# Per-layer embedding products moved to the routing gap, gate products in three rounded parts, the expert ring's third load held back

**Trace summary.** The page is one execution under the profiler, slowest core; times in us unless marked ns, Lnnn a source line. Parts: engine busy times, 40 slices in busy tenths (PEclk is TensorE's granted clock), DMA queues, the critical chain, the costliest instruction groups (busy, mean ns, idle before and its releaser), DMA issues.

```text
span 1361.0 us, 14253 instructions
## 1 busy us (share of the span) xinstructions
PE 1157.9 (85%) x5492; PEld 646.5 (48%) x5492; DVE 488.0 (36%) x981; ACT 347.7 (26%) x761; POOL 207.5 (15%) x273
## 2 busy tenths in 40 slices
PE   6999888996599788869999989899938997878796
PEld 4887556554333233324478865565523332322342
DVE  6335636434412111105442554472343121111243
ACT  4235545300011111113232454460000111111221
POOL 4004420101111111000120242201011111100001
PEclk8999998997699999889999999999958999989998
DMA  8210003314699999974041100215086999999601
GB/s 253 82 66 1 1 1 124 155 62 167 261 413 419 420 422 420 422 285 182 1 155 55 67 1 1 83 42 201 31 347 248 420 420 421 421 421 408 227 0 77
DMA packets 66796, 279.09 MB, mean 205 GB/s; under 512 B 16944, under 2 KB 17968, under 8 KB 41904
## 3 DMA queue, kind: packets, MB, share of 16 engines
q1 hardware_dynamic: 57520, 261.48, 47.8%
q0 software_dynamic: 9216, 16.80, 3.3%
HBM read 271.95 MB, written 23.07 MB: 217 GB/s over the span
## 4 chain that ended last, share of the span: by engine, by line
PE 61%; DMA 18%; DVE 9%; ACT 5%; SPq 4%; issue 2%; POOL 0%; DVEq 0%; POOLq 0%; ACTq 0%
DMA low<-in_w_up 13%; PE bank L1755 10%; PE bank L1709 8%; PE bank L1853 8%; PE bank L1537 6%; PE bank L1513 4%; PE bank L1772 3%; PE bank L1550 3%; PE bank L1501 3%; PE bank L1561 3%; DMA high<-in_w_up 2%; PE bank L1631 2%; SPq L452 2%; PE bank L1623 2%; SPq L448 2%
## 5 line engine op out<-in xcount | busy, mean ns | idle before, releaser
L1315 DVE TENSOR_TENSOR high<-high,bank 128x256 f32<-128x256 f32 x32 | 19.3, 605 | 268.3 <-ACT high L911 268.3
L1853 PE MATMUL bank<-high,low 128*128 128x512 f32 x256 | 111.7, 593 | 2.8 <-DVE low L1051 2.8
L1709 PE MATMUL bank<-low,high 128*128 128x512 f32 x256 | 112.9, 595 | 0.0
L1755 PE MATMUL bank<-low,high 128*64 128x512 f32 x384 | 95.4, 654 | 17.5 <-DMA low<-in_w_up 17.5
L1772 PE MATMUL bank<-low,high 128*64 128x512 f32 x352 | 80.4, 598 | 12.0 <-ACT high L913 12.0
L1755 PE MATMUL bank<-low 128*64 128x512 f32 x320 | 77.2, 639 | 15.0 <-DMA low<-in_w_up 15.0
L911 ACT ACTIVATE high<-bank 128x256 f32<-128x256 f32 x32 | 12.3, 383 | 300.1 <-PE bank L1755 300.1
L623 POOL TENSOR_TENSOR low<-low 128x128 f32<-128x128 f32 (+3 forms) x64 | 65.6, 1043 | 134.6 <-DVE low L1142 134.6
L1853 PEld LDWEIGHTS bank<-high,low 128*128 128x128 f32 x256 | 47.9, 190 | 59.7 <-issue 56.4
L1709 PEld LDWEIGHTS bank<-low,high 128*128 128x128 f32 x256 | 47.6, 190 | 54.9 <-issue 54.9
L650 POOL DMA_INDIRECT low<-x_rows,tok_i x32 | 32.8, 1026 | 243.4 <-PE bank L1745 207.1
(11 more groups left out here) (252 smaller groups left out, 2072.6 us busy)
## 6 DMA issues: line engine op xcount, KB each, us to landing
low<-in_w_gate SPq DMA_DIRECT2D x22, 2048.0 KB, 29.5
low<-in_w_up SPq DMA_DIRECT2D x22, 2048.0 KB, 35.1
low<-in_w_down SPq DMA_DIRECT2D x22, 2048.0 KB, 34.4
high<-in_w_gate SPq DMA_DIRECT2D x10, 2048.0 KB, 26.5
high<-in_w_up SPq DMA_DIRECT2D x10, 2048.0 KB, 32.2
high<-in_w_down SPq DMA_DIRECT2D x10, 2048.0 KB, 32.8
low<-in_w_in SPq DMA_DIRECT2D x6, 2048.0 KB, 12.9
low<-in_w_out SPq DMA_DIRECT2D x2, 4096.0 KB, 12.8
```

The lines of the kernel that those rows point to most:

```text
L1709: last = pe.matmul(ps(2 * (k % 2) + kind), oT[kind][:, m, t * P:(t + 1) * P], w_o[:, c, half * HALF:(half + 1) * HALF], start=(m == 0), st ...
L1755: last = pe.matmul(ps(2 + b, lo=SLOT * e, hi=SLOT * (e + 1)), xgT[b][:, c, SLOT * e:SLOT * (e + 1)], w_gu[2 * slot + e][:, :, c], start=(c ...
L1853: last = pe.matmul(ps(6 + k % 2), xT[:, c, t * P:(t + 1) * P], w_g[:, c, cols], start=(c == 0), stop=(c == DC - 1))
```

**Starting point.**

- median of 3 runs: 1362.87 us (1358.86 to 1363.16)
- profiled execution, its own time: 1362.76 us
- profiled execution, span: 1361.0 us
- TensorE busy: 1157.9 us (85%)
- VectorE / ScalarE / GpSimd busy: 488.0 / 347.7 / 207.5 us
- DMA, mean over the span: 205 GB/s
- chain that ended last: PE / DMA / DVE: 61% / 18% / 9%

**Reference program.**

```python
def hier_moe(x, ...):          # router: group top-1, then expert top-2 inside the group
    for e in range(N_EXPERTS): # 32 experts, D_EXPERT = 256
        hid = jax.nn.silu(t @ w_gate[e]) * (t @ w_up[e])
        y = y + combine[:, e:e + 1] * (hid @ w_down[e])

for i in range(DEPTH):         # 2 layers
    ...
    h = h + mixed @ w_out[i]
    h = h + hier_moe(rmsnorm(h, g_moe[i]), ...)
    gate = sigmoid(rmsnorm(h, g_ple[i]) @ w_pg[i])   # 512x1024 @ 1024x1024
    h = h + gate * (p[i] @ w_pe[i])                  # 512x256 @ 256x1024
return rmsnorm(h, g_final)
```

**Modification.**

- The loads of `w_pe` and `p`, the turning of `p` and the eight embedding products go from behind the last pair to the output projection and the routing. The result `emb_new` is stored to DRAM (`emb_rows`) and read back into `emb` behind the experts.
- The load of pair 2 waits until the first two gathers have landed and `emb_rows` is stored; `emb_new` and `w_e` lie in the same buffer as that pair's weights.
- The gate and up weights of the last pair come in two halves, by contraction chunks, each with a signal of its own.
- Each fp32 gate product becomes three products of rounded (fp32r) operands. ScalarE makes the high parts of weights and rows, VectorE the low parts; the norm's gain is multiplied into the weights instead of the rows.
- The semaphores of the overflow loop are merged (not shown).

```diff
+    emb_rows = nc.dram_tensor("emb_rows", [S, D], fp32, kind="Internal").ap()
...
-    w_e = cut(LATENT + DC * D, PC, D)
-    p_tok = cut(LATENT + (DC + PC) * D, NT, PE_IN)
-    pT = cut(LATENT + (DC + PC) * D, PC, S)
+    w_e = cut(ARENA, PC, D)
+    p_tok = cut(ARENA + PC * D, NT, PE_IN)
+    pT = cut(ARENA + (PC + 1) * D, PC, S)
+    emb_new = cut(ARENA + (PC + 2) * D, NT, D)
+    assert ARENA + (PC + 2) * D <= ARENA + W_UP
...
+    g_hi = rounded("g_hi", ARENA + DC * SBW, DC, D)
+    g_lo = rounded("g_lo", LATENT, DC, D)
...
+                sp.dma_start(w_e, io["w_pe"].rearrange("l (p c) n -> l p c n", c=PC)[L]).then_inc(w_e_in.sem, 16)
+                sp.dma_start(p_tok, io["p"].rearrange("l b (t p) n -> (l b) p t n", p=P)[L]).then_inc(w_e_in.sem, 16)
...
-                for n in range(1, RING):
-                    load_gate_up(n, n)
-                    load_down(n, n)
+                load_gate_up(1, 1)
+                load_down(1, 1)
+                emb_v = emb_rows.rearrange("(t p) d -> t p d", p=P)
+                for t in range(NT):
+                    sp.wait_ge(emb_out.sem, emb_out.at(L, 2 * (t + 1)))
+                    sp.dma_start(emb_v[t], emb_new[:, t]).then_inc(emb_stored.sem, 16)
+                for b in range(2):
+                    sp.wait_ge(x_got[b].sem, x_got[b].at(L, 16))
+                sp.wait_ge(emb_stored.sem, emb_stored.at(L, 16 * NT))
+                load_gate_up(2, 2)
+                load_down(2, 2)
...
-                for n in range(PAIRS // 6 * 6 + RING, PAIRS):
-                    sp.wait_ge(gu_done.sem, gu_done.at(L, n - RING + 1))
-                    load_gate_up(n, n % RING)
-                    sp.wait_ge(dn_done.sem, dn_done.at(L, n - RING + 1))
-                    load_down(n, n % RING)
+                sp.wait_ge(gu_done.sem, gu_done.at(L, PAIRS - RING))
+                for k in range(2):
+                    for j, of in enumerate((gate_v, up_v)):
+                        cols = slice(k * DC // 2 * DE, (k + 1) * DC // 2 * DE)
+                        to = slice((j * DC + k * DC // 2) * DE, (j * DC + (k + 1) * DC // 2) * DE)
+                        sp.dma_start(w_pair[LAST][:, :, to], of[L * PAIRS + PAIRS - 1][:, :, cols]).then_inc(last_in[k].sem, 16)
+                sp.wait_ge(dn_done.sem, dn_done.at(L, PAIRS - RING))
+                load_down(PAIRS - 1, LAST)
                 sp.wait_ge(dn_done.sem, dn_done.at(L, PAIRS - 2))
-                sp.dma_start(w_e, io["w_pe"].rearrange("l (p c) n -> l p c n", c=PC)[L]).then_inc(w_e_in.sem, 16)
-                sp.dma_start(p_tok, io["p"].rearrange("l b (t p) n -> (l b) p t n", p=P)[L]).then_inc(w_e_in.sem, 16)
...
                 for t in range(NT):
                     if t == NT - 1:
+                        sp.dma_start(emb[:, 0], emb_v[0]).then_inc(emb_in[0].sem, 16)
                         sp.wait_ge(h_moe.sem, h_moe.at(L, 1))
                     sp.dma_start(back[t % 3], y_rows.rearrange("(a t p) d -> t p a d", a=2, p=P)[t]).then_inc(back_in[t].sem, 16)
+                for t in range(1, NT):
+                    sp.dma_start(emb[:, t], emb_v[t]).then_inc(emb_in[t].sem, 16)
...
+                act.wait_ge(p_flip.sem, p_flip.at(L, PC))
+                for j in range(PC):
+                    act.activation(pT[:, j], ps(6 + j), ACT.Copy).then_inc(pT_ready.sem, 1)
+                def emb_evict(k):
+                    act.wait_ge(emb_done.sem, emb_done.at(L, k + 1))
+                    act.activation(emb_new[:, k // 2, (k % 2) * HALF:(k % 2 + 1) * HALF], ps(k % 4), ACT.Copy).then_inc(emb_out.sem, 1)
                 for t in range(NT):
                     mean_square(1, t, wo_out, 2 * (t + 1))
+                for k in range(4):
+                    emb_evict(k)
                 act.wait_ge(e_in.sem, e_in.at(L, 1))
...
+                def gate_high(half, c):
+                    if c == 0:
+                        act.wait_ge(w_g_in[half].sem, w_g_in[half].at(L, 16))
+                    cols = slice(half * HALF, (half + 1) * HALF)
+                    act.activation(g_hi[:, c, cols], w_g[:, c, cols], ACT.Copy,
+                                   scale=g_norm[:, 2, L, c:c + 1]).then_inc(g_hi_ready.sem, 1)
+                def ple_high(t):
+                    act.wait_ge(flipped.sem, flipped.at(L, NT + t + 1))
+                    for g in range(2):
+                        act.activation(x_hi[:, 4 * g:4 * g + 4, t * P:(t + 1) * P],
+                                       ps(2 * (t % 2) + g).rearrange("p (a b) -> p a b", a=4), ACT.Copy).then_inc(ple_hi.sem, 1)
+                for c in range(DC):
+                    gate_high(0, c)
...
-                for k in range(2 * NT):
-                    if k == 0:
-                        act.wait_ge(x_over.sem, x_over.at(L, 1))
-                    act.wait_ge(emb_done.sem, emb_done.at(L, k + 1))
-                    act.activation(emb[:, k // 2, (k % 2) * HALF:(k % 2 + 1) * HALF], ps(4 + k % 2), ACT.Copy).then_inc(emb_out.sem, 1)
-                    if k == 3 or k == 6:
-                        mean_square(2, k // 3 - 1, h_moe, k // 3)
-                for t in range(2, NT):
-                    mean_square(2, t, h_moe, t + 1)
+                act.wait_ge(x_over.sem, x_over.at(L, 1))
+                for c in range(DC):
+                    gate_high(1, c)
+                mean_square(2, 0, h_moe, 1)
+                mean_square(2, 1, h_moe, 2)
+                ple_high(0)
+                mean_square(2, 2, h_moe, 3)
+                mean_square(2, 3, h_moe, 4)
...
+                def gate_low(half, c):
+                    dve.wait_ge(g_hi_ready.sem, g_hi_ready.at(L, half * DC + c + 1))
+                    cols = slice(half * HALF, (half + 1) * HALF)
+                    dve.scalar_tensor_tensor(g_lo[:, c, cols], w_g[:, c, cols], g_norm[:, 2, L, c:c + 1], g_hi[:, c, cols].bitcast(fp32),
+                                             ALU.mult, ALU.subtract).then_inc(g_lo_ready.sem, 1)
+                def ple_split(t):
+                    for g in range(2):
+                        dve.wait_ge(ple_hi.sem, ple_hi.at(L, 2 * t + g + 1))
+                        at = (slice(None), slice(4 * g, 4 * g + 4), slice(t * P, (t + 1) * P))
+                        dve.tensor_tensor(x_lo[at], ps(2 * (t % 2) + g).rearrange("p (a b) -> p a b", a=4), x_hi[at].bitcast(fp32),
+                                          ALU.subtract).then_inc(ple_lo.sem, 1)
+                for c in range(DC):
+                    gate_low(0, c)
...
-                    dve.wait_ge(emb_out.sem, emb_out.at(L, k + 1))
+                    dve.wait_ge(emb_in[k // 2].sem, emb_in[k // 2].at(L, 16))
...
+                gate_low(1, 0)
+                gate_low(1, 1)
                 combine(0)
+                for c in range(2, 5):
+                    gate_low(1, c)
                 scaled(2, 0)
                 combine(1)
-                turned(2, 0, 0)
+                ple_split(0)
+                for c in range(5, DC):
+                    gate_low(1, c)
                 scaled(2, 1)
                 combine(2)
                 scaled(2, 2)
                 combine(3)
-                turned(2, 1, 2)
+                ple_split(1)
...
+                    if k == 1:
+                        pe.wait_ge(w_e_in.sem, w_e_in.at(L, 2 * 16))
+                        for j in range(PC):
+                            for v in range(NT):
+                                last = pe.transpose(ps(6 + j, P, off=v * P), p_tok[:, v, j:PE_IN:PC], ident[:])
+                            last.then_inc(p_flip.sem, 1)
                     if half == 0 and t:
+                        if t == 1:
+                            pe.wait_ge(pT_ready.sem, pT_ready.at(L, PC))
                         if t >= 2:
                             pe.wait_ge(xT_ready.sem, xT_ready.at(L, 2 * (t - 1)))
                         turn_tile(1, t - 1, 6)
...
+                def embeddings(k):
+                    t, cols = k // 2, slice((k % 2) * HALF, (k % 2 + 1) * HALF)
+                    if k < 4:
+                        pe.wait_ge(wo_out.sem, wo_out.at(L, 2 * NT - 1 + k // 2))
+                    else:
+                        pe.wait_ge(emb_out.sem, emb_out.at(L, k - 3))
+                    for j in range(PC):
+                        last = pe.matmul(ps(k % 4), pT[:, j, t * P:(t + 1) * P], w_e[:, j, cols], start=(j == 0), stop=(j == PC - 1))
+                    last.then_inc(emb_done.sem, 1)
+                for k in range(3):
+                    embeddings(k)
                 pe.wait_ge(xT_ready.sem, xT_ready.at(L, 2 * (NT - 1)))
                 turn_tile(1, NT - 1, 6)
+                embeddings(3)
                 route(NT - 1)
+                embeddings(4)
+                embeddings(5)
                 pe.wait_ge(memb_ready.sem, memb_ready.at(L, 1))
                 for t in range(NT + 1):
                         last = pe.matmul(ps(5, NE, off=t * NE), before_b[:] if k == t else ones_b[:], memb_b[:, k],
```

(100 more changed lines are left out.)

14 lines of the change are left out of this document (5 added, 9 removed).

**Forecast.** The DMA queue was taken to bound the expert stage, TensorE the gate stage. Terms: 11.3 + 3.5 + 3 + 1 + 1 - 1.2 = 18.6 us a layer, 37 for two, less 3: 34 us, so 1329 us, range 1314 to 1345.

**Outcome.** Run time went down by 1.1%.

| | before | after |
|---|---|---|
| median | 1361.98 us (4 runs, 1358.86 to 1363.16) | 1346.93 us (4 runs, 1344.91 to 1350.9) |
| ratio | | 0.9893, 95% interval 0.988 to 0.9905 |
| profiled execution, span | 1361.0 us | 1346.2 us |
| TensorE busy | 1157.9 us | 1135.2 us |
| VectorE / ScalarE busy | 488.0 / 347.7 us | 508.8 / 375.3 us |

The kernel is 15 us faster. 34 us were forecast (1329 us, range 1314 to 1345), so the sign was right and the size was less than half.

What follows compares the result with a forecast made beforehand.

Steps and rivals of the forecast that it cites:

- the hand-over to the next layer: Between the two layers: 3 us of the summed saving would be given back by the first layer's passing to the next.
- turning `p`: Output projection: turning `p` inside it would cost 1.2 us a layer.
- the gate products: Gate stage: three rounded products at 0.681 us replace one fp32 at 0.858; over 64 products, 11.3 us a layer saved.
- the last pair's halves: End of expert stage: when the last weights land, half the gate and up products remain; about 3.5 us a layer saved.
- the third pair's load: Expert stage: held back, it cuts the first gather from 8.4 to about 4 us; stream starts some 3 us sooner.
- The lower clock: Gate stage: TensorE would enter the gate products with a lower clock once the embedding products are gone; no separate size given.
- The embedding products: Tail: 7.4 us of products leave, but they filled a hole needed for combining and norms; 1 us a layer counted.
- The other 1 us: Ahead of the gate weights: 1.5 MB less to transfer would save 1 us a layer.
- The premise: Expert stage: the DMA queue sets the end; from the first gate and up products' end the chain ends in weight transfers.

Runs made afterwards that it cites:

- the filler: The changed kernel plus 90 small identity matmuls ahead of the first tile's turning and 12 behind it, results unused, to keep TensorE busy; 1348.93 us.

**Why the prediction was wrong.**

It had the sign right and forecast 34 us where 15 came. Two of its errors went the other way and kept the miss smaller: the 3 us taken off for the hand-over to the next layer were not lost, and turning `p` cost 0.9 us a layer instead of 1.2. For both layers together the gate products fell 15.0 us short of their forecast, the last pair's halves 5.4 and the third pair's load at least 4.6. These figures come from separate runs and stages and do not add up exactly to the 19 us missing. The steps in turn:

**The gate products (forecast 11.3 us a layer, the step that failed).** Three rounded products were to replace one fp32 product, at 0.681 instead of 0.858 us. The rate was right: 72 of them take 16.35 us, 0.227 each. But the gain of one product was multiplied by all 64 of the layer, as if TensorE set the pace of the whole stage, and the splitting was put at nothing, as lying mostly under the wait for the rows. TensorE sets the pace from the second of four tiles on. **The main cause of the small gain is that the second tile's products start later than before, counted from the landing of the expert rows: 29.0 us after it instead of 25.3 in the second layer, 29.0 instead of 25.8 in the first.** TensorE stands 2.4 us there, because ScalarE, which works through its instructions one behind the other, had the mean squares of the third and fourth tile, a table load of 1.28 us and the first sigmoid ahead of the high part of the second tile. With nothing changed but ScalarE's order (each tile's split ahead of the next mean squares) the second tile started 25.8 us after the landing, in both layers, and the kernel took 1338.09 us instead of 1346.93, with 60.5 us from the landing to the end of the gate products in the second layer where the changed kernel has 65.4 and the one before 68.3. With the gate products alone put back to fp32 it took 1354.56 us: the rounded products are worth 7.6 us in all, not 22.6.

The second layer's account closes. Of the 11.3 us forecast, 2.8 belong to the 16 products of the first tile, which end ahead of the wait (16 x 0.177); 3.7 go with the later start; 1.9 go because the 24 products behind the wait took 7.38 us instead of 5.46. That leaves 2.9 us, by which the way from the landing to the end of the gate products got shorter.

ScalarE is not short of time there: between 1268 and 1300 us it stands idle 20.7 us, waiting for VectorE to combine the tiles. The fourth tile is combined 24.0 us after the landing where it was 20.7 before, and VectorE's row of work now holds, ahead of it, six low parts of gate weights (two times 2.0 us) and 1.9 us of waiting for ScalarE's high part of the first tile. Whether moving those weight splits ahead of the landing would help was not tried. With ScalarE's new order the next thing in line is its first sigmoid, which must clear the bank that the second tile writes into; TensorE waits 1.2 us for it in the second layer.

The Trainium skill, page "ScalarE: Activation LUTs", section "What ACT_TABLE_LOAD costs", gives some 1283 ns for the load itself; the trace's 1.28 us agrees. The page adds a drain of about 1380 ns, and nothing of that size stands ahead of the load or between it and the sigmoid here (the mean square ends at 1294.07, the load runs from 1294.08 to 1295.36, the sigmoid starts at 1295.38). So the measured 1.28 us is what counts here.

**The lower clock (forecast in words, at no price of its own).** With the embedding products gone TensorE idles 20.6 us ahead of the first tile and enters at a granted clock of 0.5, the 1.2 GHz level. The Trainium skill, page "TensorE: Matmul & The Clock Gate", section "What's actually happening", describes it the same way, as a clock that is low by default and released by activity; the 0.5 here after the idle time agrees. With fp32 gate products in the changed kernel the first 16 matmuls took 8.71 us, against 7.13 before: 1.6 us. That is real, but it was not what held the change back: with TensorE kept busy through the gap the first tile ran at the full granted clock and the kernel took 1348.93 us, as much as without; its wait for the second tile grew from 2.4 to 4.6 us. With ScalarE's new order and the filler together the wait for the first sigmoid grew from 1.2 to 2.6 us.

**The embedding products (forecast 1 us a layer from their leaving).** The forecast that they filled a hole was right: the fp32 kernel with them moved needed 69.4 us from the rows' landing to the end of the gate products, before it was 68.3. (Of the 16.0 us of embedding products in the second layer 6.4 stood behind the landing, near the forecast's 7.4.) The other 1 us, for 1.5 MB less ahead of the gate weights, had nothing to win: in the gate stage of neither layer did TensorE wait for gate weights in the kernel before. In the gap around the routing they cost nothing either. Turning `p` takes 0.9 us inside the output projection, but with TensorE busy in the gap the routing products of a tile take 1.72 us instead of 3.64, and from the last products of the output projection to the first gather's issue the first layer takes 26.3 us instead of 29.1. Over the whole way from the first layer's seventh gate product to the second layer's first gather nothing is left of that: 336.0 us before, 336.1 after. The gap is 2.3 us shorter there too, but the way from the first rounded products to the end of the output projection takes 2.4 us more, of which turning `p` explains 0.9; the rest stays open.

**The third pair's load (forecast 3 us a layer).** The first gather did get quicker, 8.5 to 5.8 us in the first layer, and the first products ended 3.5 us sooner, 2.0 of them counted from the gather's issue. The step from there failed: the fourth pair's load is issued sooner, but it queues behind the held-back third one, which fills the 12 us in which the DMA engines moved 46 GB/s before and now move 419. With the last pair's weights in whole transfers the last of them landed 237.7 us after the first gather's issue in the first layer and 236.9 in the second; before it was 237.8 and 238.3. This term gained nothing in one layer and 1.4 us in the other, and without the wait for the gathers the two expert stages were 2.2 to 3.4 us shorter together. The premise was too wide as well: the chain of the kernel before ends in TensorE's products until 1101 us and only then in weight transfers, not from the first products on.

**The last pair in halves (forecast 3.5 us a layer).** The products ended 4.7 and 2.0 us sooner than with whole transfers, about the forecast. Behind them 2.8 and 2.3 us were lost: the scatter took 6.13 and 4.50 us instead of 3.31 and 3.55. With whole transfers the kernel took 1348.1 us; the halves are worth 1.6 us by these stages and 1.2 by the medians, less than the runs spread. Why the scatter is slower is not shown. That the load of the gate weights is still landing at that time would fit, but the kernel before, with whole transfers too, took 4.7 and 6.23 us for it.

**The hand-over (forecast 3 us lost).** None were lost: from the first layer's seventh gate product to the end of the next layer's first products it is 31.8 us in both kernels.

What stays open: whether ScalarE's order also keeps the clock up behind the second wait. 24 products there took 7.37 and 7.38 us in the changed kernel and 5.73 with the new order. But among kernels with the old order they took 7.30 and 7.36 with TensorE kept busy in the gap, and 5.74 to 5.78 with the third load not held back or with the last weights in whole transfers. So of the 8.8 us between the medians, 6.4 are the earlier start of the second tile in two layers, and the rest may be chance.

**What to carry to other kernels.**

A cheaper product saves time only for those tiles whose start TensorE itself sets. Before multiplying a rate by a count, follow the first tiles from the last landing through every engine that has to touch them, in the order in which each engine's instructions stand. A split that one tile needs should not stand behind the norm of a later one, nor the read that frees a bank behind work that could come after it. And where a transfer is moved from one side of a hole in the DMA's work to the other, draw the queue: a stream that was idle behind it has its hole filled, and not its end moved.

**What the runs showed of the hardware.**

- The same scatter of 128 rows took 3.3 to 6.2 us at the end of the expert stage. It took 3.31 and 3.55 us in the changed kernel with the last pair in whole transfers, 6.13 and 4.50 us with the halves, and 4.7 and 6.23 us before the change; what sets it was not isolated.
- TensorE's granted clock behind a wait of 2.4 us differed between kernels with the same order of work there: 24 rounded products took 7.38 us at a mean granted clock of 0.77 in one and 5.74 us at 1.00 in another.
- Kernels that differ only in later stages differed by up to 4 us at the first gather's issue (344.7 to 348.8 us), part of it from the clock in the first products; differences of a stage are better read from its own start.
